# Attention on Trainium2: the own unit's mask multiplied into the exponentials by GpSimd and VectorE, in place of mask products on TensorE

## The chip, the cores and the metric

The kernel runs on the 8 cores of one Trainium2 chip. Each core has five engines with a queue of their own: TensorE (PE, with its weight loads PEld), VectorE (DVE), ScalarE (ACT), GpSimd (POOL) and SyncE (SP). The metric is the device time of the slowest core, in microseconds; the median of the runs counts. Each core takes one of the 8 prompt sequences (2048 tokens) and 16 of the 128 sample sequences (4 tokens each).

## The reference

One inference step of two layers: retention and a SwiGLU FFN, then sliding-window attention and a SwiGLU FFN. The change lies in the prompt's attention. There are 16 query heads in 4 groups, 4 key/value heads of width 64, and blocks of 128 tokens; a query reads its own position and the 128 before it, that is the block before and its own block, each masked to a triangle:

```python
    i = jnp.arange(SWA_BLOCK)[:, None]
    j = jnp.arange(2 * SWA_BLOCK)[None, :]
    d = SWA_BLOCK + i - j                    # query pos - key pos
    mask = (d >= 0) & (d <= WINDOW) & ((n > 0) | (j >= SWA_BLOCK))
    s = jnp.einsum('bnqhgd,bnkhd->bnhgqk', q, k).astype(F32) * (SWA_HEAD_DIM ** -0.5)
    s = jnp.where(mask[None, :, None, None], s, -jnp.inf)
    p = jax.nn.softmax(jnp.concatenate([s, sink], axis=-1), axis=-1)[..., :-1]
    return jnp.einsum('bnhgqk,bnkhd->bnqhgd', p.astype(v.dtype), v)
```

The sink is one learned score per head. Queries and keys are RMS-normalized per head and rotated first.

## The kernel before

Four stages follow each other on each core: retention (64 steps, to about 710 us of the profiled span), the first FFN, attention (about 1190 to 1417), and the second FFN with the sample tokens' attention in its first part. Each engine has a hand-written program (`pe_swa`, `act_swa`, `dve_swa`, `pool_swa` for attention); its instructions run in the order written, and engines wait for each other by semaphores (`wait_ge` on a named signal and a key). Nothing is reordered.

Attention runs over 16 tiles of 128 queries (`n_`), one round each. A round treats two head pairs (`m` = 0, 1; a pair is two key/value heads with 4 query heads each) and for each pair one or two units: the key block before (`n_` - 1, absent for tile 0) and the own one (`n_`). `units` lists them in that order. For a pair and a unit:

- `pe_scores` (line 839) makes the transposed scores, keys on the partitions and 2 x 4 x 128 queries in two PSUM banks, by one product per half, on 64 rows each. For both units together it first issues the four score products, then four more products that add the mask: the identity matrix times `band`, a constant of 0 and -1e30 in two triangles (index 0 for the block before, 1 for the own block). Signal `s_ps` follows each unit's mask products.
- `act_exp` (line 1320) turns the scores into `pT` = exp(scores / 8) in bf16, 128x1024 per unit. There are four `pT` buffers.
- `pe_pv` (line 855) multiplies `pT` with `vaug`, the values and a column of ones that gives the denominators. It waits for `pT` of both units.
- `dve_on` divides by the denominator and the sink into `o_n`; `pe_out`, `act_out`, `pe_omm` and `dve_om` transpose it, multiply by the output weights and add to the residual `X`.

In the same round the next tiles are prepared: `pe_kv` and `pe_q2` project tile `n_` + 2; `dve_front_q` and `dve_front_k` multiply projections by cosine and sine tables (`qa`, `qb`); `pool_rot` (line 1946) combines them in two GpSimd instructions on `qa`, `qb`; `dve_norm_qk` (line 1693) scales the rotated rows into `kd` and `q_r`, with two operands from SBUF; `pe_ftr` (line 817) transposes `kd` and `q_r` of tile `n_` + 1, and `act_ftr` copies them out as `kT`, `qT`.

The order on the queues around the change:

- TensorE (`pe_swa`, line 890): scores of pair 0, `pe_out` of the tile before, `pe_kv`, `pe_omm` of the tile before, scores of pair 1, `pe_ftr`, PV of pair 0, one half of `pe_q2`, PV of pair 1, a norm's transposes, the other half of `pe_q2`.
- VectorE (`dve_swa`, line 1738): `dve_front_q`, `dve_front_k`, `dve_norm_qk`, `dve_om`, `dve_on` of pair 0 and of pair 1, a norm.
- GpSimd (`pool_swa`, line 1955): `pool_tab` (the next tables), `pool_rot`, in tiles 14 and 15 a weight load for the second FFN, and `pool_rs` (one column for a norm).
- ScalarE (`act_swa`, line 1337): exponential of the first unit of pair 0, `act_out`, exponential of the second unit, copies and small work for the next tile, both exponentials of pair 1, `act_ftr`, a norm, squares of the next q projection.

Of the kernel before, what the change touches and what calls it, by code (L numbers as in the profile page):

```python
# [10 lines left out]
ALU = mybir.AluOpType  # L11
# [134 lines left out]
qa qb fss kd q_r kf dn0 dn1 o_n  # L146
tab rot
sn_ps pn pnm oacc ck_ps kTc s2_ps pc pcm av_ps dsb dln dex osn
init pinit esk""".split()
DMAS = """gainT cid band cmask nmask kcol epsc rowmask s0in0 s0in1 sso0 sso1 spo w0 w1 w2 w3 w4 w5 scos ssin gq esink esinkp  # L150
kso vso ks2 vs2o kpo vpo yo kc0 kc1 kc2 kc3 vc0 vc1 vc2 vc3 dec0 dec1 sdec0 sdec1""".split()

# [5 lines left out]
def build_consts():  # L158
    c = {}
    lg = _ret_lg()  # L160
    inv = (np.float32(1.0) / np.power(np.float32(10000.0), np.linspace(0.0, 1.0, RDK // 2, dtype=np.float32))).astype(np.float32)
    pos = np.concatenate([np.arange(SEQ, dtype=np.float32),
                          np.tile(np.float32(PAST) + np.arange(TS, dtype=np.float32), NB)]).astype(np.float32)
    ang = (inv[:, None] * pos[None, :]).astype(np.float32)
    c["c_rcos"] = np.cos(ang).astype(np.float32)
    c["c_rsin"] = np.sin(ang).astype(np.float32)
    i = np.arange(128, dtype=np.float32)
    diff = i[None, :] - i[:, None]
    decT = np.zeros((128, RH, 128), np.float32)
    for h in range(RH):  # L170
        decT[:, h, :] = np.where(diff >= 0, np.exp(-(i[:, None] + 1.0) * lg[h]), 0.0)
    c["c_decT"] = decT.astype(np.float32)
    tt = np.tile(np.arange(TS, dtype=np.float32), NB)
    epsc = np.zeros((128, 2 * RH), np.float32)
    for h in range(RH):
        epsc[:, h] = EPS * np.exp(-2.0 * (i + 1.0) * lg[h])
        epsc[NS:, RH + h] = EPS * np.exp(-2.0 * (tt + 1.0) * lg[h])
    c["c_epsc"] = epsc
    kcol = np.zeros((128, 2 * RH), np.float32)
    for h in range(RH):  # L180
        kcol[:, h] = np.exp((127.0 - i) * lg[h])
        kcol[:NS, RH + h] = np.exp((TS - 1.0 - tt) * lg[h]) / 16.0
    c["c_kcol"] = kcol
    bj = np.arange(NS) // TS
    tj = (np.arange(NS) % TS).astype(np.float32)
    same = (bj[:, None] == bj[None, :])
    dd = tj[None, :] - tj[:, None]
    sdec = np.zeros((NS, RH, NS), np.float32)
    for h in range(RH):
        sdec[:, h, :] = np.where(same & (dd >= 0), np.exp(-(tj[:, None] + 1.0) * lg[h]), 0.0) / 16.0  # L190
    c["c_sdec"] = sdec
    c["c_rowmask"] = np.stack([np.roll(bj[:, None] == np.arange(NB)[None, :], 32 * k_, axis=0) for k_ in range(2)], -1).astype(np.float32)
    c["c_ident"] = np.eye(128, dtype=np.float32)
    sinv = (np.float32(1.0) / np.power(np.float32(10000.0), np.arange(0, HD, 2, dtype=np.float32) / np.float32(HD))).astype(np.float32)
    spos = np.zeros((128, NT + 1), np.float32)
    for b in range(NT):
        spos[:, b] = b * 128 + np.arange(128)
    spos[:NS, NT] = np.float32(PAST) + tt
    sang = (spos[:, :, None] * sinv[None, None, :]).astype(np.float32)
    c["c_scos"] = np.cos(sang).astype(np.float32)  # L200
    c["c_ssin"] = np.sin(sang).astype(np.float32)
    kk = np.arange(128)
    bm = np.zeros((128, 2, 128), np.float32)
    bm[:, 0, :] = np.where(kk[:, None] >= kk[None, :], 0.0, -1e30)
    bm[:, 1, :] = np.where(kk[:, None] <= kk[None, :], 0.0, -1e30)
    c["c_band"] = bm
    c["c_cmask"] = (kk[:, None] >= np.arange(TS)[None, :]).astype(np.float32)
    c["c_nmask"] = (same & (dd >= 0)).astype(np.float32)
    return c
# [6 lines left out]
class Step:  # L216
# [622 lines left out]
    def pe_scores(self, e, n_, m, pairs):  # L839
        s, b = self.sig, self.b  # L840
        e.wait_ge(s["ktT"], n_)
        e.wait_ge(s["qT"], n_)
        e.wait_ge(s["band"], 0)
        us = list(zip(self.units(n_), pairs[2 - len(self.units(n_)):]))
        for kb, pair in us:
            ps = self.two(e, ("s", n_, m, kb), pair, "pT", (n_, m, kb))
            for hf in range(2):
                e.mm(ps[:, hf, :], b[f"kT{kb % 3}"][hf * 64:(hf + 1) * 64, m, :], b[f"qT{n_ % 2}"][hf * 64:(hf + 1) * 64, 4 * m:4 * m + 4, :], True, False)
        for kb, pair in us:
            ps = self.pr(pair)  # L850
            for hf in range(2):
                o = e.mm(ps[:, hf, :], b["ident"], b["band"][:, 1 if kb == n_ else 0, :].unsqueeze(1).broadcast_to([128, 4, 128]), False, True)
            o.then_inc(s["s_ps"], (n_, m, kb))

    def pe_pv(self, e, n_, m, pair):
        s, b = self.sig, self.b
        us = self.units(n_)
        for kb in us:
            e.wait_ge(s["pT"], (n_, m, kb))
            e.wait_ge(s["vaug"], kb)  # L860
        e.wait_ge(s["init"], "vaug")
        ps = self.two(e, ("pv", n_, m), pair, "o_n", (n_, m))
        for hf in range(2):
            pv = ps[:, hf, 0:260].rearrange("p (a b) -> p a b", a=4)
            for g in range(4):
                for i, kb in enumerate(us):
                    o = e.mm(pv[:, g, :], b[f"pT{self.pti[(n_, m, kb)]}"][:, hf, g, :], b[f"vaug{kb % 4}"][:, 2 * m + hf, :], i == 0, i == len(us) - 1)
        o.then_inc(s["pv_ps"], (n_, m))
# [468 lines left out]
    def act_swa(self, e):  # L1337
        s, b = self.sig, self.b
        e.wait_ge(s["esink"], 0)
        e.act(b["esink"], b["esink"], AF.Exp).then_inc(s["esk"], 0)  # L1340
        e.wait_ge(s["esinkp"], 0)
        e.act(b["esinkp"], b["esinkp"], AF.Exp).then_inc(s["esk"], 1)
        self.act_kv(e, 1)
        self.act_sqq(e, 1)
        for n_ in range(NT):
            us = self.units(n_)
            self.act_exp(e, n_, 0, us[:1])
            if n_ > 0:
                self.act_out(e, n_ - 1)
            self.act_exp(e, n_, 0, us[1:])  # L1350
            if n_ + 2 <= NT:
                self.act_kv(e, n_ + 2)
            if n_ + 1 <= NT:
                self.act_rs(e, n_ + 1)
            self.act_nsq(e, *self.norm_at(n_))
            self.act_exp(e, n_, 1, us)
            if n_ + 1 <= NT:
                self.act_ftr(e, n_ + 1)
            self.act_nhb(e, *self.norm_at(n_))
            if n_ + 2 <= NT:  # L1360
                self.act_sqq(e, n_ + 2)
# [370 lines left out]
    def dve_om(self, e, n_):  # L1732
# [2 lines left out]
        e.wait_ge(s["om_ps"], n_)  # L1735
        e.tt(x, x, flat(self.r2("om", n_)), ALU.add).then_inc(s["fx"], ("om", n_))

    def dve_swa(self, e):
        self.dve_front_k(e, 1)
        for n_ in range(NT):  # L1740
            if n_ + 1 <= NT:
                self.dve_front_q(e, n_ + 1)
            if n_ + 2 <= NT:
                self.dve_front_k(e, n_ + 2)
            if n_ + 1 <= NT:
                self.dve_norm_qk(e, n_ + 1)
            if n_ > 0:
                self.dve_om(e, n_ - 1)
            self.dve_on(e, n_, 0)
            self.dve_on(e, n_, 1)  # L1750
            if n_ > 0:
                self.dve_norm(e, *self.norm_at(n_ - 1))
# [202 lines left out]
    def pool_swa(self, e):  # L1955
        s, b = self.sig, self.b
        self.load_piece(e, self.pno["fg10"])
        for n_ in range(NT):
            if n_ + 2 <= NT:
                self.pool_tab(e, n_ + 2)  # L1960
            self.pool_rot(e, n_ + 1)
            if n_ == NT - 2:
                self.load_piece(e, self.pno["fu10"])
            if n_ == NT - 1:
                self.load_piece(e, self.pno["fo10"])
            self.pool_rs(e, *self.norm_at(n_))
        self.loaded = self.pno["fo10"]
        e.wait_ge(s["ft_ps"], ("q", NT))
        e.wait_ge(s["kf"], NT)
        for q in range(4):  # L1970
            if q == 2:
                e.wait_ge(s["pv_ps"], (NT - 1, 1))
            e.dma(b[f"kc{q}"], self.din["ck"][4 * q:4 * q + 4].rearrange("b k d -> k b d")).then_inc(s[f"kc{q}"], q)
            e.dma(b[f"vcc{q}"], self.din["cv"][4 * q:4 * q + 4].rearrange("b k d -> k b d")).then_inc(s[f"vc{q}"], q)
            if q == 1:
                for t in range(11, NT):
                    self.pool_rs(e, 3, t)
        self.loaded = self.pno["fg11"]
        self.load_piece(e, self.loaded)
        self.pool_rs(e, 3, NT)  # L1980
# [235 lines left out]
```

## Time and profile before

| what | value |
|---|---|
| median of 3 runs (lowest to highest) | 1918.19 us (1915.78 to 2264.33) |
| the profiled execution's own time | 1919.52 us |
| its span on the slowest core (core 4) | 1918.0 us |
| spans of the 8 cores | 1906.5 to 1918.0 us |
| TensorE busy (share of the span) | 1827.3 us (95%) |
| VectorE, ScalarE, GpSimd busy | 1055.1, 761.1, 352.7 us |
| mean granted TensorE clock, core 4 | 0.992 |

A row of the order of time reads: start in us, length in us, engine, line of the kernel, operation, what is written from what, how many instructions were merged, and in brackets how long the engine had been idle and what ended that. Line numbers of rows are those of small helpers (L87 is every matmul, L90 every transpose, L93 every activation, L96 every tensor-tensor instruction), so an instruction is known by its tiles. Matmuls are pipelined: the time between the starts of two groups says more than the length of one. In a table of stretches each engine has its busy share or time and the number of instructions; the granted clock of TensorE is 1.00 at 2.4 GHz and 0.50 at 1.2 GHz.

### The profile page before, as it was taken

How to read it: one execution, taken by the hardware profiler on the slowest of the kernel's cores; microseconds unless marked ns; L12 is line 12 of the kernel's file. 1: busy time of each engine (PE TensorE's matmuls, PEld its weight loads, DVE VectorE, ACT ScalarE, POOL GpSimd, SP SyncE). 2: the span in 40 equal slices, each digit the busy share in tenths (PEclk: the TensorE clock that was granted, in tenths of full speed). 3: DMA queues.
4: the chain of work that ended last, by engine and by line, in shares of the span. 5: the costliest groups of instructions: out<-in, count | busy, mean ns of one | idle time of the engine just before them, and what ended most of it. 6: DMA issues, size and time to landing. Idle time of an engine off the chain costs nothing.

```text
span 1918.0 us, 31041 instructions; the slowest of 8 cores (1906.5 to 1918.0 us)
## 1 busy us (share of the span) xinstructions
PE 1827.3 (95%) x10656; PEld 868.2 (45%) x10850; DVE 1055.1 (55%) x1454; ACT 761.1 (40%) x1248; POOL 352.7 (18%) x529
## 2 busy tenths in 40 slices
PE   3889999999999999999999998999999999999998
PEld 1444444444444444444444444555544444444444
DVE  2577677767677863333333457677754333433444
ACT  2765555555567750111111145677764211011110
POOL 3332222322232320000000013334331000000000
PEclk9999999999999999999999999999999999999999
DMA  9943663573583451814113043000043244030313
GB/s 183 205 129 96 158 156 117 143 171 111 140 169 115 128 123 24 126 26 66 23 28 50 1 66 55 13 2 1 4 73 45 44 66 66 1 50 1 50 44 138
DMA packets 103833, 153.89 MB, mean 80 GB/s; under 512 B 6464, under 2 KB 56640, under 8 KB 103616
## 3 DMA queue, kind: packets, MB, share of 16 engines
q0 software_dynamic: 59920, 59.91, 23.0%
q1 hardware_dynamic: 43760, 91.97, 14.9%
q8 instruction: 91, 1.49, 0.3%
q14 instruction: 62, 0.51, 0.1%
HBM read 167.08 MB, written 48.76 MB: 113 GB/s over the span
## 4 chain that ended last, share of the span: by engine, by line
PE 86%; DMA 5%; issue 3%; DVE 3%; ACT 2%; POOL 1%; DVEq 0%; SPq 0%; ACTq 0%; POOLq 0%
PE ps L87 83%; PE ps L90 3%; DMA wt<-w_ret_in 1%; DMA ss_out<-S 1%; DVE X L96 1%; DMA S<-state 1%; ACT hb L93 1%; DMA wt<-w_ffn_in 1%; DMA X<-xp 1%; DVE HT L96 0%; DVE S L102 0%; POOL small L96 0%; ACT gated L93 0%; POOL qa L96 0%; DVE gated L102 0%
## 5 line engine op out<-in xcount | busy, mean ns | idle before, releaser
L87 PE MATMUL ps<-HT,wt 128*128 128x512 bf16 (+1 forms) x4085 | 763.4, 343 | 18.0 <-DMA wt<-w_ret_in 9.1
L87 PEld LDWEIGHTS ps<-HT,wt 128*128 128x128 bf16 x4160 | 350.7, 98 | 410.6 <-issue 28.6
L96 DVE TENSOR_TENSOR X<-X,ps 128x1024 f32<-128x1024 f32 (+1 forms) x306 | 354.2, 1160 | 103.0 <-PE ps L87 99.0
L93 ACT ACTIVATE sgl<-ps 128x512 bf16<-128x512 f32 (+2 forms) x188 | 109.5, 582 | 746.0 <-PE ps L87 743.6
L96 DVE TENSOR_TENSOR aT<-sgl,ps 128x512 bf16<-128x512 bf16 (+2 forms) x188 | 125.8, 669 | 487.3 <-ACT sgl L93 487.3
L87 PE MATMUL ps<-wt,HT 128*128 128x512 bf16 (+1 forms) x1433 | 340.4, 383 | 15.6 <-DMA wt<-w_ret_in 6.8
L87 PE MATMUL ps<-wt,aT 128*128 128x512 bf16 (+1 forms) x1469 | 322.9, 380 | 3.9 <-DVE aT L96 1.8
L87 PEld LDWEIGHTS ps<-wt,aT 128*128 128x128 bf16 (+1 forms) x1496 | 140.3, 99 | 170.3 <-issue 9.8
L87 PEld LDWEIGHTS ps<-wt,HT 128*128 128x128 bf16 (+1 forms) x1496 | 134.9, 99 | 161.8 <-issue 34.2
L102 DVE SCALAR_TENSOR_TENSOR Sf<-Sf,ps 128x1024 f32<-128x1024 f32 x60 | 73.1, 1219 | 95.1 <-PE ps L87 90.7
L87 PE MATMUL ps<-wt,oTg 128*128 128x512 bf16 x494 | 119.7, 379 | 1.0
L117 POOL DMA_DIRECT2D wt<-w_ffn_in x24 | 21.8, 913 | 516.3 <-PE ps L87 516.0
L96 DVE TENSOR_TENSOR HT<-ps,gainT 128x1024 bf16<-128x1024 bf16 (+1 forms) x68 | 80.4, 1186 | 29.9 <-PE ps L90 17.8
L96 POOL TENSOR_TENSOR small<-small 128x1 f32<-128x1 f32 (+1 forms) x136 | 80.8, 594 | 23.9 <-POOL small L99 13.0
L93 ACT ACTIVATE hb<-X,small 128x1024 bf16<-128x1024 f32 (+1 forms) x68 | 78.0, 1149 | 17.0 <-POOL small L96 16.8
L102 DVE SCALAR_TENSOR_TENSOR S<-S,ps 128x1024 f32<-128x1024 f32 x64 | 78.1, 1220 | 4.9 <-PE ps L87 3.3
L87 PEld LDWEIGHTS ps<-wt,oTg 128*128 128x128 bf16 x512 | 50.1, 98 | 60.4 <-issue 0.2
L93 ACT ACTIVATE hb<-X 128x1024 bf16<-128x1024 f32 (+1 forms) x66 | 69.3, 1049 | 17.2 <-DVE X L96 15.9
L93 ACT ACTIVATE pT<-ps 128x1024 bf16<-128x1024 f32 x62 | 61.9, 1023 | 35.0 <-PE ps L87 35.0
L96 POOL TENSOR_TENSOR qa<-qa,qb 128x640 f32<-128x640 f32 (+1 forms) x34 | 51.6, 1540 | 123.1 <-DVE qb L96 123.1
L93 ACT ACTIVATE vc<-ps 128x512 bf16<-128x512 f32 x64 | 38.2, 597 | 86.3 <-PE ps L87 83.5
L99 POOL TENSOR_SCALAR small<-small 128x1 f32<-128x1 f32 (+1 forms) x68 | 19.0, 280 | 286.9 <-ACT hb L93 284.0
(146 smaller groups left out, 1666.2 us busy)
## 6 DMA issues: line engine op xcount, KB each, us to landing
S<-state SPq DMA_DIRECT2D x64, 512.0 KB, 3.6
ss_out<-S SPq DMA_DIRECT2D x64, 512.0 KB, 3.0
wt<-w_ffn_in POOLq DMA_DIRECT2D x16, 1024.0 KB, 15.2
X<-xp SPq DMA_DIRECT2D x16, 512.0 KB, 11.3
wt<-w_ret_in POOLq DMA_DIRECT2D x8, 1024.0 KB, 14.5
wt<-w_ffn_out POOLq DMA_DIRECT2D x8, 1024.0 KB, 12.5
yp<-X SPq DMA_DIRECT2D x16, 512.0 KB, 2.7
wt<-w_ffn_in POOLq DMA_DIRECT2D x8, 768.0 KB, 11.5
```

The source lines that it names most:

```text
L87: return Done(self.raw and self.raw.matmul(out, lhsT=lhsT, rhs=rhs, start=start, stop=stop))
L90: return Done(self.raw and self.raw.transpose(out=out, in_=in_, identity=ident))
L93: return Done(self.raw and self.raw.activation(out=out, in_=in_, func=func, **kw))
L96: return Done(self.raw and self.raw.tensor_tensor(out=out, in0=in0, in1=in1, op=op))
L99: return Done(self.raw and self.raw.tensor_scalar(out=out, in0=in0, scalar1=s1, scalar2=None, op0=op0))
L102: return Done(self.raw and self.raw.scalar_tensor_tensor(out=out, in0=in0, scalar=scalar, in1=in1, op0=op0, op1=op1))
L117: return Done(self.raw and self.raw.dma_start(out=out, in_=in_))
```

## The change

The own unit's triangle becomes a constant of 1 and 0 in `band[:, 1]`, and its two mask products per pair go. `pe_scores` issues the own unit first (`order` is `units` reversed), with its signal right behind its two score products, then the unit before with two mask products as they were. `act_swa` makes the exponentials in the same new order. A new function `mask` multiplies the own unit's `pT` in place by the triangle, 128x1024 in bf16 with the triangle broadcast over the 8 heads: GpSimd does it for pair 0, behind `pool_rot`, and VectorE for pair 1, behind `dve_om`. `pe_pv` waits for it by two new signals, `pmp` and `pmd`.

```diff
--- before.py
+++ after.py
@@ -146,7 +146,7 @@
 qa qb fss kd q_r kf dn0 dn1 o_n
 tab rot
 sn_ps pn pnm oacc ck_ps kTc s2_ps pc pcm av_ps dsb dln dex osn
-init pinit esk""".split()
+init pinit esk pmp pmd""".split()
 DMAS = """gainT cid band cmask nmask kcol epsc rowmask s0in0 s0in1 sso0 sso1 spo w0 w1 w2 w3 w4 w5 scos ssin gq esink esinkp
 kso vso ks2 vs2o kpo vpo yo kc0 kc1 kc2 kc3 vc0 vc1 vc2 vc3 dec0 dec1 sdec0 sdec1""".split()
 
@@ -202,7 +202,7 @@
     kk = np.arange(128)
     bm = np.zeros((128, 2, 128), np.float32)
     bm[:, 0, :] = np.where(kk[:, None] >= kk[None, :], 0.0, -1e30)
-    bm[:, 1, :] = np.where(kk[:, None] <= kk[None, :], 0.0, -1e30)
+    bm[:, 1, :] = kk[:, None] <= kk[None, :]
     c["c_band"] = bm
     c["c_cmask"] = (kk[:, None] >= np.arange(TS)[None, :]).astype(np.float32)
     c["c_nmask"] = (same & (dd >= 0)).astype(np.float32)
@@ -841,16 +841,22 @@
         e.wait_ge(s["ktT"], n_)
         e.wait_ge(s["qT"], n_)
         e.wait_ge(s["band"], 0)
-        us = list(zip(self.units(n_), pairs[2 - len(self.units(n_)):]))
-        for kb, pair in us:
+        for kb, pair in zip(self.order(n_), pairs):
             ps = self.two(e, ("s", n_, m, kb), pair, "pT", (n_, m, kb))
             for hf in range(2):
-                e.mm(ps[:, hf, :], b[f"kT{kb % 3}"][hf * 64:(hf + 1) * 64, m, :], b[f"qT{n_ % 2}"][hf * 64:(hf + 1) * 64, 4 * m:4 * m + 4, :], True, False)
-        for kb, pair in us:
-            ps = self.pr(pair)
+                o = e.mm(ps[:, hf, :], b[f"kT{kb % 3}"][hf * 64:(hf + 1) * 64, m, :], b[f"qT{n_ % 2}"][hf * 64:(hf + 1) * 64, 4 * m:4 * m + 4, :],
+                         True, kb == n_)
+            if kb == n_:
+                o.then_inc(s["s_ps"], (n_, m, kb))
+        if n_ > 0:
+            ps = self.r2("s", n_, m, n_ - 1)
             for hf in range(2):
-                o = e.mm(ps[:, hf, :], b["ident"], b["band"][:, 1 if kb == n_ else 0, :].unsqueeze(1).broadcast_to([128, 4, 128]), False, True)
-            o.then_inc(s["s_ps"], (n_, m, kb))
+                o = e.mm(ps[:, hf, :], b["ident"], b["band"][:, 0, :].unsqueeze(1).broadcast_to([128, 4, 128]), False, True)
+            o.then_inc(s["s_ps"], (n_, m, n_ - 1))
+
+    def order(self, n_):
+
+        return self.units(n_)[::-1]
 
     def pe_pv(self, e, n_, m, pair):
         s, b = self.sig, self.b
@@ -858,6 +864,7 @@
         for kb in us:
             e.wait_ge(s["pT"], (n_, m, kb))
             e.wait_ge(s["vaug"], kb)
+        e.wait_ge(s["pmd" if m else "pmp"], n_)
         e.wait_ge(s["init"], "vaug")
         ps = self.two(e, ("pv", n_, m), pair, "o_n", (n_, m))
         for hf in range(2):
@@ -1343,7 +1350,7 @@
         self.act_kv(e, 1)
         self.act_sqq(e, 1)
         for n_ in range(NT):
-            us = self.units(n_)
+            us = self.order(n_)
             self.act_exp(e, n_, 0, us[:1])
             if n_ > 0:
                 self.act_out(e, n_ - 1)
@@ -1735,6 +1742,15 @@
         e.wait_ge(s["om_ps"], n_)
         e.tt(x, x, flat(self.r2("om", n_)), ALU.add).then_inc(s["fx"], ("om", n_))
 
+    def mask(self, e, n_, m, sig):
+
+
+        s, b = self.sig, self.b
+        e.wait_ge(s["pT"], (n_, m, n_))
+        e.wait_ge(s["band"], 0)
+        pT = b[f"pT{self.pti[(n_, m, n_)]}"].rearrange("p h g q -> p (h g) q")
+        e.tt(pT, pT, b["band"][:, 1, :].unsqueeze(1).broadcast_to([128, 8, 128]), ALU.mult).then_inc(s[sig], n_)
+
     def dve_swa(self, e):
         self.dve_front_k(e, 1)
         for n_ in range(NT):
@@ -1746,6 +1762,7 @@
                 self.dve_norm_qk(e, n_ + 1)
             if n_ > 0:
                 self.dve_om(e, n_ - 1)
+            self.mask(e, n_, 1, "pmd")
             self.dve_on(e, n_, 0)
             self.dve_on(e, n_, 1)
             if n_ > 0:
@@ -1959,6 +1976,7 @@
             if n_ + 2 <= NT:
                 self.pool_tab(e, n_ + 2)
             self.pool_rot(e, n_ + 1)
+            self.mask(e, n_, 0, "pmp")
             if n_ == NT - 2:
                 self.load_piece(e, self.pno["fu10"])
             if n_ == NT - 1:
```

## Rows read from the trace of the kernel before

**Rows 1.** Attention's rounds: busy us of PE, PEld, DVE, ACT, POOL; clock, DMA share, GB/s
```profile
1195.00:1405.00 210.00, 204.61 (x1626) 104.62 (x1655) 154.38 (x268) 151.27 (x240) 79.53 (x116) 0.99 0.08 13
```

**Rows 2.** Chain that ended last, one round: start us, length us, what
```profile
1287.17 0.45 PE ps L90 x8
...
1297.98 0.56 PE ps L90 x10
1298.54 0.49 PE ps L87 x16
...
1301.24 0.45 PE ps L90 x8
```

**Rows 3.** Mask products: all by their tile (ns), then order of time
```profile
L87 PE MATMUL ps<-band,ident x124: 379/379/634, 1191.5 to 1408.1; 128*128 128x512 bf16 x124
...
1289.81 1.04 PE L87 MATMUL ps<-band,ident 128*128 128x512 bf16 x4
1290.69 0.61 PE L90 MATMUL ps<-ident,o_n 128*128 128x128 bf16 x8
```

**Rows 4.** Order of time, VectorE in that round
```profile
1295.35 0.43 DVE L96 TENSOR_TENSOR kd<-qa,sst 128x256 bf16<-128x256 f32 x1 [0.28 <-POOL qa L96]
1295.69 1.28 DVE L96 TENSOR_TENSOR q_r<-qa,sst 128x512 bf16<-128x512 f32 x2
1296.90 1.21 DVE L96 TENSOR_TENSOR X<-X,ps 128x1024 f32<-128x1024 f32 x1
1299.14 0.17 DVE L96 TENSOR_TENSOR dn<-ps,esink 128x8 f32<-128x8 f32 x1 [1.03 <-PE ps L87]
```

**Rows 5.** Order of time, GpSimd in that round
```profile
1292.21 3.04 POOL L96 TENSOR_TENSOR qa<-qa,qb 128x640 f32<-128x640 f32 x2 [8.28 <-DVE qb L96]
1295.95 0.51 POOL L99 TENSOR_SCALAR small<-small 128x1 f32<-128x1 f32 x1 [0.70 <-ACT hb L93]
```

**Rows 6.** Groups by line (busy us, mean ns), or by tile (min/median/max ns)
```profile
L96 POOL TENSOR_TENSOR qa<-qa,qb 128x640 f32<-128x640 f32 x32 | 48.6, 1541 | 113.8 <-DVE qb L96 113.8
L96 POOL TENSOR_TENSOR tabs<-gq,scos 128x64 f32<-128x64 f32 x32 | 10.1, 317 | 0.0
L96 POOL TENSOR_TENSOR qr<-ta,tb x32: 1257/1524/1586, 34.3 to 632.5; 128x512 bf16<-128x512 f32 x32
L96 DVE TENSOR_TENSOR pn<-pn,nmask x1: 685/685/685, 1445.1 to 1445.1; 64x1024 bf16<-64x1024 bf16 x1
```

**Rows 7.** VectorE's small copy and GpSimd in retention; GpSimd's one-element instruction
```profile
L105 DVE COPY qpad<-qk_s x64: 152/170/1125, 64.1 to 684.9; 128x8 bf16<-128x8 bf16 x64
...
436.04 1.03 DVE L105 COPY qpad<-qk_s 128x8 bf16<-128x8 bf16 x1
...
435.51 3.02 POOL L96 TENSOR_TENSOR qr<-ta,tb 128x512 bf16<-128x512 f32 x2 [2.94 <-DVE tb L96]
...
L99 POOL TENSOR_SCALAR small<-small x68: 216/223/754, 7.2 to 1503.3; 128x1 f32<-128x1 f32 x64, 64x1 f32<-64x1 f32 x4
```

**Rows 8.** Chain that ended last, round 0
```profile
1196.88 1.30 DVE q_r L96 x2
1198.18 0.24 issue
```

**Rows 9.** Busy time by stretches of 1 us; the clock is third from the end
```profile
1181.00:1182.00 1.00, 0.23 (x5) 0.26 (x6) 1.00 (x3) 0.38 (x1) 1.00 (x2) 1.00 0.41 23
...
1406.00:1407.00 1.00, 0.15 (x2) 0.12 (x2) 0.61 (x1) 1.00 (x2) 1.00 (x2) 1.00 0.00 0
...
1408.00:1409.00 1.00, 0.78 (x3) 0.34 (x3) 0.51 (x2) 1.00 (x3) 1.00 (x2) 0.50 0.00 0
...
1443.00:1444.00 1.00, 0.00 (x0) 0.00 (x0) 0.00 (x0) 0.99 (x2) 0.92 (x2) 1.00 0.00 0
...
1445.00:1446.00 1.00, 0.97 (x8) 0.97 (x10) 0.95 (x2) 0.92 (x1) 1.00 (x3) 0.54 0.23 20
...
1447.00:1448.00 1.00, 1.00 (x4) 0.34 (x3) 1.00 (x1) 0.14 (x1) 0.54 (x1) 0.50 1.01 116
```

## The prediction and its working

> **What bounds the kernel now.** I read the views in this order: busy time by stretch, to find where the change acts; the chain of waits through one attention round, for what sets its length; the order of time on each engine in that round, for what stands close behind; and then, over the whole kernel, rows that price what the round does not yet hold. In the attention stage TensorE is busy 97% of the time [rows 1]. The chain shows why: from one end of the second head pair's PV products (1287.17, where eight transposes follow) to the next (1301.24) it runs on TensorE alone [rows 2], and 1301.24 - 1287.17 = 14.07 us is a round. So a product taken out is worth its whole duration, until another loop becomes as long.
>
> That loop is near. It starts at the same end of PV: VectorE normalizes, scales the next tile's projections, GpSimd rotates them (its two instructions end at 1292.21 + 3.04 = 1295.25 [rows 5]), VectorE makes `kd` and `q_r` (1295.35 to 1296.97 [rows 4]), and TensorE transposes `q_r` in the ten transposes at 1297.98 [rows 2]. `q_r` is ready only about 1 us before TensorE takes it.
>
> **Removed.** Four band products stand between 1289.81 and 1290.69, so one takes 0.22 us; the stage has 124 [rows 3]. The change keeps two per head pair for 15 tiles, 60, and removes 64: 4 in a round, 0.88 us, 14 us in all. TensorE's own work in a round falls to 14.07 - 0.88 = 13.19 us.
>
> **Moved.** The own unit's scores and exponential come first. TensorE issues the same products, no DMA moves, and ScalarE has the same instructions; its first exponential of a pair waits for two score products where it waited for six products. That is earlier, and no engine waits longer for it: I cost it at nothing. GpSimd's weight loads in rounds 14 and 15 and its small norm work stand behind the new mask and start one mask later; what needs them comes a tile or a stage later. If that cover went, the price would be one mask's length, once for a load.
>
> **Added on VectorE.** One product of 128x1024 in bf16 from SBUF per round. The nearest row is `pn` times its mask, the same width and types on 64 partitions: 0.69 us [rows 6]. It stands between the residual add, which ends at 1298.11, and the wait for the first PV, over at 1299.14 [rows 4]: 1.03 us of idle time hide it. PV of the second pair, which needs it, starts about 2 us after the first (1298.54 against some 1300.7 on the chain [rows 2]). If the cover were gone it would cost at most 0.69 us a round.
>
> **Added on GpSimd.** The same product, with no such row on GpSimd. Its two-input instructions take 0.317 us for 64 elements and 1.541 us for 640 [rows 6]: 2.125 ns an element and 0.18 us. So 1024 elements take 0.18 + 2.18 = 2.36 us. Those rows are f32; half the price per element because of bf16 would make 1.27 us, and the lengthening by a quarter that `qr` shows between its shortest and its longest (1257 to 1586 ns [rows 6]) 3.0 us. I take 2.36, nearest to the plain rows. It stands right behind the rotation, and PV of the first pair waits for it. `pT` is there long before, so it starts when the rotation ends. Behind the mask in GpSimd's queue stand the norm's small work and the next tables, which are wanted a round later. Behind TensorE's new waits stand half of the next q projection, the second pair's PV and the norm's transposes, and VectorE's `o_n` and ScalarE's squares wait for those: a late mask shifts the loop as a whole.
>
> **What it does to `kd` and `q_r`.** This decides the case. Both read two SBUF operands, and they become ready to run at the moment when GpSimd starts the mask. The trace has no VectorE product of two SBUF operands that starts inside a long GpSimd instruction. It shows the two engines in each other's way in both directions, though [rows 7]. A copy of 8 elements takes 152 ns at best and 170 in the median, but 1030 at 436.04: GpSimd ran two `qr` instructions from 435.51, 3.02 us together, and the copy ended near 437.06, when the first of them was over. And GpSimd's one-element instruction, 223 ns in the median, took 0.51 us at 1295.95 [rows 5], while `q_r` ran. So I take it that the later one waits for the whole of the other.
>
> The SBUF — State Buffer page of the Trainium skill says so outright (section Who interferes with whom): a VectorE instruction with two SBUF inputs contends with a GpSimd instruction that reads SBUF, and whichever issues first holds the shared pair for the entire instruction. By that rule the sum is the one below, near 1950; were it not to hold for these two, it would be the first rival's, near 1908; no row here shows it for a product.
>
> Who is first: GpSimd's consecutive instructions overlap a little (two of 1.541 us in 3.04 us, so 0.04 us), and `kd` starts 0.10 us after the rotation's end. So the mask goes first, by 0.14 us.
>
> **The sum.** The loop, from one end of PV to the next: to the end of the rotation 1295.25 - 1287.17 = 8.08; the mask 2.36 - 0.04 = 2.32; `kd` and `q_r` 1.62; handover to TensorE 0.24, as in round 0 [rows 8]; `q_r`'s transposes, PV, half the q projection, PV, 1301.24 - 1298.09 = 3.15 (two of the ten transposes, 0.11 us, are `kd`'s). Together 15.41 us, 1.34 more than 14.07. Rounds 1 to 14: 18.8 us. In round 0 the chain already passes through `q_r` [rows 8], so it takes the whole mask, 2.3 us, and the removed products give nothing. Round 15 has other waits, and I count nothing. That is 21 us.
>
> Then the clock. In each such round TensorE would idle 15.41 - 13.19 = 2.2 us, in two pieces around `kd`'s transposes. Three comparable stretches are in the trace [rows 9]: after 1443, where no product runs, the granted clock is 0.54 at 1445 and still 0.50 at 1447; after 1406 (busy 0.15) it is 0.50 at 1408; after 1181 (busy 0.23, with transposes between) it stays at 1.00 all along. Three microseconds at half the clock (1.2 for 2.4 GHz) lose 1.5 us of work, and they come just when TensorE resumes on the loop. I take it for half the rounds: 14 x 0.5 x 1.5 = 10.5 us.
>
> The profiled execution took 1919.5 us, its span 1918.0. 1919.5 + 21 + 10.5 = 1951. The profiled execution is 1.3 us above the median of the runs, 1918.2, so a median of **1950 us**, 1.7% slower.
>
> **Rivals.**
> 1. The other side: nothing blocks. `kd` and `q_r` run beside the mask. Then the loop through `q_r` is 8.08 + 1.72 + 0.24 + 3.15 = 13.19 us, the one through the mask 8.08 + 2.32 + 0.24 + 2.70 (PV to PV, 1298.54 to 1301.24) = 13.34, TensorE's work 13.19. A round becomes 13.34, 0.73 shorter, 10 us over 14 rounds: 1909 in the profiled execution, 1908 as a median. For it: no VectorE product of two SBUF operands is seen waiting. Against it: both readings of rows 7. It decides from a mask of about 1 us: 14.07 - 8.08 - 1.62 - 0.24 - 3.15 = 0.98, below which even a blocking mask loses nothing.
> 2. The clock falls in every round, or the mask takes 3.0 us. All rounds at half the clock: 14 x (1.34 + 1.5) + 2.3 = 42 us, 1960 as a median. A mask of 3.0 us adds 0.64 x 15 = 10 us to the forecast, also 1960. For it: the longest stall in rows 9 did fall. Against it: the row at 1181.
> 3. VectorE is first. `kd` and `q_r` keep their place, and the mask starts when they end: 8.08 + 1.72 + 2.36 + 0.24 + 2.70 = 15.10, 14 x 1.03 + 2 = 16 us, 1935, and up to 1945 with the clock. For it: the lead is only 0.14 us.
> 4. The mask is twice as fast as its f32 rows, 1.27 us, and blocks: 14.32 a round, 3.5 us and 1 in round 0: 1923.
>
> **How the numbers follow.** Mask first, with the clock at full in some rounds: 0.40, between 1938 and 1956. Rival 2: 0.30, all of it above 1956.6. Rival 3: 0.10. Rival 1: 0.15. Rival 4: 0.05. 1950 is that of the first. Its own range is 1938 to 1956. The signs are mixed, so the range that should hold 8 in 10 reaches from rival 1 to rival 2, 1907 to 1966. 2% is 38.4 us, about what a measurement of this kernel can tell from no change: faster by that is out of reach, as 14 us is all that is removed (0.02 of rival 1's share, for what I have not seen); slower by that is rival 2 and 0.02 at the upper edge of the forecast's case, 0.32; the rest is 0.66.
>
> **What would show it.** The round's length on the chain: 15.4 us and more, against 13.3 for rival 1. `kd` lasting some 2.7 us in place of 0.42, or starting as late, with the mask beside it; if the mask lasts near 4 us with `kd` at 0.42, VectorE was first. The mask's own duration, 2.36 us. TensorE idle before `kd`'s and `q_r`'s transposes, released by VectorE, about 2.2 us a round. The granted clock of the stage, 1.0 or below. VectorE's mask at 0.69 us with no one waiting for it. The prediction is wrong if VectorE's products do not wait for GpSimd, or if bf16 makes GpSimd's product short.

## The result and the profile after

| what | before | after |
|---|---|---|
| median | 1917.45 us | 1955.4 us (1949.2 to 2005.2, 4 runs) |
| ratio of times, 95% interval | 1 | 1.0186 [1.0172, 1.02] |
| profiled execution; its span (slowest core) | 1919.52; 1918.0 us | 1949.2; 1947.7 us |
| span of core 1 in both | 1910.1 us | 1947.7 us |
| spans of the 8 cores | 1906.5 to 1918.0 us | 1943.8 to 1947.7 us |
| mean granted TensorE clock of the cores | 0.991 to 0.994 | 0.981 to 0.984 |

The kernel is 1.86% slower. In one run of each kernel (2264.33 and 2005.2 us) the cores of one die were slower at a lower granted clock, and the ratio leaves these two out: it gives 0.0186 x 1917.45 = 35.7 us, where the two medians, which hold them, differ by 38.0.

A round is measured here from the start of the eight `q_r` transposes to the next such start, in the order of time of TensorE, on core 1 of both. The fourteen middle rounds took 198.1 us before (14.07 in most) and 232.7 after: 34.6 us more. After, they fall into two kinds: four of 15.62 to 15.77, ten of 16.64 to 17.15. Three of the four (rounds 2, 7 and 8) ran at a clock of 1.00 throughout; round 1 began at the low clock that round 0 left behind, as it did before the change (mean clock 0.87, before 0.90). The ten long rounds (3 to 6 and 9 to 14) are long on every core, but for round 3 on core 6. Round 0 went from 16.66 to 18.49.

Busy time by stretch, the kernel after, the stretch of [rows 1] with the same columns:

```profile
1195.00:1405.00 210.00, 187.48 (x1384) 92.50 (x1385) 161.83 (x242) 131.49 (x200) 91.04 (x114) 0.91 0.02 3
```

TensorE is busy 89% of the stretch where it was 97%, and its clock is 0.91 where it was 0.99. An idle engine and a slower one are two separate losses.

The order of time of one round at the full clock (the counterpart of [rows 4] and [rows 5]; other engines and instructions left out):

```profile
1304.10 3.04 POOL L96 TENSOR_TENSOR qa<-qa,qb 128x640 f32<-128x640 f32 x2 [8.16 <-DVE qb L96]
...
1307.09 2.12 POOL L96 TENSOR_TENSOR pT<-pT,band 128x1024 bf16<-128x1024 bf16 x1
1307.24 2.25 DVE L96 TENSOR_TENSOR kd<-qa,sst 128x256 bf16<-128x256 f32 x1 [0.28 <-POOL qa L96]
...
1309.42 1.28 DVE L96 TENSOR_TENSOR q_r<-qa,sst 128x512 bf16<-128x512 f32 x2
1309.64 0.27 PE L90 MATMUL ps<-ident,kd 128*128 128x128 bf16 x2 [0.63 <-DVE kd L96]
...
1310.62 1.21 DVE L96 TENSOR_TENSOR X<-X,ps 128x1024 f32<-128x1024 f32 x1
1310.96 0.61 PE L90 MATMUL ps<-ident,q_r 128*128 128x128 bf16 x8 [1.04 <-DVE q_r L96]
...
1311.75 0.68 DVE L96 TENSOR_TENSOR pT<-pT,band 128x1024 bf16<-128x1024 bf16 x1
...
1311.98 0.65 PE L87 MATMUL ps<-vaug,pT 128*128 128x65 bf16 x16 [0.41 <-DVE X L96]
```

The mask starts at 1307.09, `kd` 0.15 us later. `kd`, 0.43 us long before, lasts 2.25 us: to 1309.49, 0.28 us after the mask's end at 1309.21. `q_r` and the residual add `X` follow in VectorE's queue. TensorE stands idle three times: 0.63 us for `kd`, 1.04 for `q_r`, and 0.41 for `X`, together 2.08 us. The third wait is the one that I had not seen. `pe_omm` leaves the output product of the tile before in the PSUM pair `z`, `X` reads it out, and `pe_pv` of the first pair writes its result into the same pair. Before, in the round of [rows 4], this PV stood in the order of time at:

```profile
1298.38 0.65 PE L87 MATMUL ps<-vaug,pT 128*128 128x65 bf16 x16
```

`X` had ended at 1298.11, only 0.27 us earlier.

By tile over all rounds (min/median/max in ns, first and last start):

```profile
L96 DVE TENSOR_TENSOR kd<-qa,sst x17: 424/2256/2265, 1176.0 to 1441.4; 128x256 bf16<-128x256 f32 x16, 64x256 bf16<-64x256 f32 x1
...
L96 POOL TENSOR_TENSOR pT<-pT,band x16: 2105/2119/2130, 1192.4 to 1441.3; 128x1024 bf16<-128x1024 bf16 x16
L96 DVE TENSOR_TENSOR pT<-pT,band x16: 677/679/684, 1195.9 to 1446.9; 128x1024 bf16<-128x1024 bf16 x16
```

The median of `kd` is 2256 ns, so it waits in nearly every round. The chain of waits through the same round (counterpart of [rows 2]), from the key/value and output products to the end of PV of the second pair:

```profile
1302.76 5.20 PE ps L87 x24
...
1308.00 1.42 issue
...
1309.44 0.58 issue
1310.02 0.68 DVE q_r L96
1310.70 1.14 DVE X L96
1311.84 0.14 issue
1311.98 2.86 PE ps L87 x40
```

Before, a round ran through TensorE alone; now it crosses `q_r` and `X`. The 1.42 us of "issue" from 1308.00 is where `kd` was held: the chain has no name for that wait, since no signal ended it, and so it goes back to TensorE's products and not to the rotation and the mask.

In the next round TensorE's clock falls. Busy time in stretches of 1 us (columns as in [rows 9]):

```profile
1325.00:1326.00 1.00, 0.27 (x2) 0.13 (x2) 1.00 (x3) 1.00 (x3) 0.79 (x2) 1.00 0.00 0
1326.00:1327.00 1.00, 0.27 (x4) 0.30 (x4) 1.00 (x2) 0.35 (x2) 1.00 (x4) 0.87 0.03 8
1327.00:1328.00 1.00, 0.99 (x13) 0.76 (x12) 1.00 (x2) 0.16 (x1) 0.49 (x2) 0.50 0.00 0
...
1329.00:1330.00 1.00, 1.00 (x4) 0.45 (x3) 0.72 (x3) 0.90 (x1) 0.00 (x0) 0.50 0.00 0
1330.00:1331.00 1.00, 1.00 (x6) 0.40 (x5) 0.23 (x1) 0.00 (x0) 0.00 (x0) 0.92 0.00 0
1331.00:1332.00 1.00, 1.00 (x26) 0.91 (x24) 0.16 (x1) 0.60 (x1) 0.00 (x0) 1.00 0.00 0
```

After two stretches with TensorE 27% busy it works at 0.50 (1.2 GHz) through PV and a part of the q projection, and is back at 1.00 by 1331. In the clock's column this is a loss, in TensorE's it is not: the engine counts as busy while it works at half the clock.

### The profile page after: what moved, and what is told of

It reads as the page before. It is cut to its first block, busy times and chain, and to the rows that moved or that the text cites. A ratio compares the mean times of both kernels' runs of the same rounds, so it can differ in the third digit from the quotient of the medians.

```text
span 1947.7 us, 31203 instructions; the slowest of 8 cores (1943.8 to 1947.7 us)
## 1 busy us (share of the span) xinstructions
PE 1844.8 (95%) x10786; PEld 867.7 (45%) x10786; DVE 1094.0 (56%) x1470; ACT 764.6 (39%) x1248; POOL 384.2 (20%) x545
## 4 chain that ended last, share of the span: by engine, by line
PE 87%; DVE 4%; issue 3%; DMA 3%; ACT 2%; POOL 0%; DVEq 0%; SPq 0%; ACTq 0%; POOLq 0%
PE ps L87 84%; PE ps L90 3%; DVE X L96 2%; DMA wt<-w_ret_in 1%; DMA ss_out<-S 1%; DVE q_r L96 1%; ACT hb L93 1%; DMA S<-state 1%; DMA X<-xp 0%; DVE HT L96 0%; DVE S L102 0%; POOL small L96 0%; ACT pT L93 0%; ACT gated L93 0%; DVE gated L102 0%
## 5 line engine op out<-in xcount | busy, mean ns | idle before, releaser
L87 PE MATMUL ps<-wt,HT 128*128 128x512 bf16 (+1 forms) x1496 | 359.6, 390 | 12.9 <-DMA wt<-w_ret_in 8.0
L117 POOL DMA_DIRECT2D wt<-w_ffn_in x24 | 21.8, 912 | 516.0 <-PE ps L87 515.7
L93 ACT ACTIVATE S0b<-S 128x1024 bf16<-128x1024 f32 x64 | 67.1, 1049 | 3.1 <-DMA S<-state 2.9
## 6 DMA issues: line engine op xcount, KB each, us to landing
X<-xp SPq DMA_DIRECT2D x16, 512.0 KB, 12.7
```

Source lines behind the costliest of these rows:

```text
L87: return Done(self.raw and self.raw.matmul(out, lhsT=lhsT, rhs=rhs, start=start, stop=stop))
L93: return Done(self.raw and self.raw.activation(out=out, in_=in_, func=func, **kw))
L117: return Done(self.raw and self.raw.dma_start(out=out, in_=in_))
```

## The experiments

Each is an edit of the changed kernel, with its ratio to the kernel before on the same chip. What was expected stands as it was written ahead of the run. Theory A was, from the first of them on: a GpSimd instruction that reads SBUF holds VectorE's instructions with two SBUF operands until it ends; the loop runs through the rotation, `kd`, `q_r`, `X` and PV; and the clock adds its part.

**1. No mask on GpSimd.** The first pair's own unit is left without its triangle.

```diff
-        e.wait_ge(s["pmd" if m else "pmp"], n_)
+        if m:
+            e.wait_ge(s["pmd"], n_)
...
-            self.mask(e, n_, 0, "pmp")     (GpSimd)
```

> The changed kernel without GpSimd's mask (pair 0's own triangle is left out; VectorE's mask stays). Theory A (GpSimd's mask holds VectorE's kd and q_r, and with them the loop): the loop without it is 8.08 us to the rotation's end, 2.86 for kd, q_r and the residual add, 0.15 handover, 2.86 for PV, half the q projection, PV: 13.95 us a round, no idle time of 2 us, clock at 1.00, kd back at 0.42 us: 1914 to 1918 us. Rival B (VectorE's mask or the new order costs something of its own): rounds above 14.1 us, 1920 or more. Rival C (nothing but TensorE's work is left): 13.2 us a round, 1907 us.

Ratio 0.9976 [0.9965, 0.9986], most rounds 13.95 us. The chain of waits for one round, from the rotation to the end of PV of the second pair:

```profile
1289.28 3.05 POOL qa L96 x2
...
1293.36 0.68 DVE q_r L96
1294.04 1.14 DVE X L96
1295.19 0.14 issue
1295.32 0.65 PE ps L87 x16
...
1296.02 2.17 PE ps L87 x23
...
1303.22 3.04 POOL qa L96 x2
```

The whole loss goes with the mask on GpSimd. The chain is the loop itself: rotation 3.04, from its end to PV 3.00 (`kd`, `q_r`, `X`), to the end of PV of the second pair 2.87, then through VectorE's division, norm and front products to the next rotation 5.03: 13.94 us. So four products fewer per round (0.88 us) give only 14.07 - 13.95 = 0.12 us in most rounds. Some rounds gain more, and the mean of the fourteen falls from 14.17 to 13.88, by 0.29 us (core 4 of both).

**2. Half the mask** (four of eight heads of the first pair; the other four are left without their triangle). If `kd` is held until the mask ends, a round must shrink by as much as the mask.

```diff
-            self.mask(e, n_, 0, "pmp")
+            self.mask(e, n_, 0, "pmp", 4)     # 4 of 8 heads
```

> The changed kernel with GpSimd's mask on four of the eight heads (the other four heads of pair 0 keep no own triangle). Theory A: the mask takes about 1.15 us in place of 2.12, kd ends 0.97 us earlier, the undisturbed round of 15.77 becomes 14.8 us, TensorE idles 1.6 us in it and the clock rarely falls: 1927 to 1934 us. Rival H (a fixed price of the extra instruction or wait on GpSimd's queue): 1945 to 1955.

Ratio 1.0053 [1.0037, 1.0068], median 1924.8 us, rounds of 14.81. That is 2 us below the expected times, with a kernel before that was 2.4 us faster on this chip (1915.05) than in the first comparison. By tile:

```profile
L96 DVE TENSOR_TENSOR kd<-qa,sst x17: 426/1290/1294, 1181.1 to 1419.5; 128x256 bf16<-128x256 f32 x16, 64x256 bf16<-64x256 f32 x1
...
L96 POOL TENSOR_TENSOR pT<-pT,band x16: 1142/1152/1172, 1197.5 to 1419.4; 128x512 bf16<-128x512 bf16 x16
```

The mask is 2119 - 1152 = 967 ns shorter, `kd` 2256 - 1290 = 966 ns, the round 15.77 - 14.81 = 0.96 us. One to one, so `kd` ends with the mask.

**3. The mask ahead of the rotation**, so that neither `kd` nor `q_r` meets it:

```diff
+            self.mask(e, n_, 0, "pmp")
             self.pool_rot(e, n_ + 1)
-            self.mask(e, n_, 0, "pmp")
```

> The changed kernel with GpSimd's mask ahead of the rotation in its queue. The mask runs while VectorE has products with one operand in PSUM. Theory A: kd is at 0.42 us again; the mask starts when the first exponential is over, some 3.8 us after PV's end, and takes 2.12, so the rotation starts near 5.9 in place of 5.0: 13.95 + 0.9 = 14.85 us a round, 1926 to 1934 us. Rival D (the cost is GpSimd's length alone, wherever the mask stands in its queue): no change to the changed kernel, 1950 to 1956. Rival E (the cost is PV's wait for a late mask, not kd): 1908 to 1918, as the mask is now early.

Ratio 1.0067 [1.0043, 1.0091], rounds of 14.92. Order of time, GpSimd and VectorE:

```profile
1283.97 2.12 POOL L96 TENSOR_TENSOR pT<-pT,band 128x1024 bf16<-128x1024 bf16 x1 [7.04 <-ACT pT L93]
1286.05 3.02 POOL L96 TENSOR_TENSOR qa<-qa,qb 128x640 f32<-128x640 f32 x2
...
1289.18 0.44 DVE L96 TENSOR_TENSOR kd<-qa,sst 128x256 bf16<-128x256 f32 x1 [1.76 <-POOL qa L96]
```

`kd` has its 0.44 us again, and GpSimd's mask costs 0.97 us a round instead of 1.82: it now delays the rotation, as an instruction in a queue, because the exponential that it waits for comes too late to let it end before the rotation could start.

**4. An instruction that only writes, in the mask's place.** This separates "reads SBUF" from "is long":

```diff
-            self.mask(e, n_, 0, "pmp")
+            self.fill(e, n_)          # e.memset(pT, 1.0).then_inc(s["pmp"], n_)
```

> GpSimd's mask is replaced by an instruction of the same queue place that only writes: it sets the own unit's exponentials of the first pair to 1 (so that unit's weights are left out of the result), and reads nothing. It tells whether kd and q_r wait for GpSimd's reading or for any long GpSimd instruction. Theory A (it is the shared reading side that is held): kd keeps 0.42 us though it starts beside the GpSimd instruction, rounds near 13.95 us if the GpSimd instruction is below about 3 us, 1912 to 1918. Rival B (any long GpSimd instruction holds VectorE's two-operand instruction until its end): kd is lengthened to the end of that instruction, and a round is 13.95 plus that instruction's length less 0.3 us; with a length near 1 us 14.65 us and 1922 to 1926.

Ratio 0.9985 [0.9974, 0.9997], most rounds 13.94. Order of time:

```profile
1305.27 3.04 POOL L96 TENSOR_TENSOR qa<-qa,qb 128x640 f32<-128x640 f32 x2 [7.17 <-DVE qb L96]
...
1308.24 0.96 POOL L108 MEMSET pT<- 128x1024 bf16 x1
...
1308.41 0.43 DVE L96 TENSOR_TENSOR kd<-qa,sst 128x256 bf16<-128x256 f32 x1 [0.28 <-POOL qa L96]
```

`kd` starts inside the GpSimd instruction, lasts 0.43 us and ends 0.36 us ahead of it. In experiment 2 a GpSimd instruction of nearly the same length (1.15 us) held it; this one does not. It is the reading that counts.

**5. The mask behind `q_r`.** GpSimd waits for `q_r`, so VectorE is first, as in rival 3:

```diff
             self.pool_rot(e, n_ + 1)
+            e.wait_ge(self.sig["q_r"], n_ + 1)
             self.mask(e, n_, 0, "pmp")
```

> The changed kernel with GpSimd's mask waiting for q_r of the next tile, so that VectorE's two-operand products go first. Theory A: kd is at 0.42 us, the mask ends 8.08 + 1.72 + 0.1 + 2.12 = 12.0 us after PV's end, PV of pair 0 waits for it, 12.0 + 0.24 + 2.86 = 15.1 us a round; TensorE idles 1.9 us in one piece, so the clock may fall in some rounds: 1934 to 1948 us, VectorE's own mask held for up to a microsecond. Rival: the wait itself is costly, at or above the changed kernel, 1955 or more.

Ratio 1.0111 [1.0095, 1.0127], most rounds 15.25 and three of 16.92. Order of time, then VectorE's mask by tile:

```profile
1282.76 3.03 POOL L96 TENSOR_TENSOR qa<-qa,qb 128x640 f32<-128x640 f32 x2 [5.15 <-DVE qb L96]
...
1284.87 0.42 DVE L96 TENSOR_TENSOR qa<-ps,tabs 128x256 f32<-128x256 f32 x1 [0.86 <-ACT vaug L93]
...
1287.45 1.21 DVE L96 TENSOR_TENSOR X<-X,ps 128x1024 f32<-128x1024 f32 x1
...
1287.73 2.12 POOL L96 TENSOR_TENSOR pT<-pT,band 128x1024 bf16<-128x1024 bf16 x1 [1.94 <-DVE q_r L96]
...
1288.67 1.73 DVE L96 TENSOR_TENSOR pT<-pT,band 128x1024 bf16<-128x1024 bf16 x1
```

```profile
L96 DVE TENSOR_TENSOR pT<-pT,band x16: 684/1826/1831, 1195.5 to 1432.5; 128x1024 bf16<-128x1024 bf16 x16
```

VectorE's mask, both operands in SBUF, starts inside GpSimd's mask and goes from 0.68 to 1.83 us in the median (1.73 here). `X`, one operand in PSUM, does not show this by its own 1.21 us, since it started before GpSimd's mask; but GpSimd's mask, which started inside `X`, kept its 2.12 us. And VectorE's product for `qa`, one operand in PSUM, starts inside the rotation and takes 0.42 us, as long as `kd`, of the same size, takes alone. With one operand in PSUM neither engine was held, whichever came first; with both in SBUF the later one was. So the number of SBUF operands decides.

**6. Both masks on VectorE**, the first pair's ahead of `dve_front_k`, where VectorE is idle and GpSimd rotates:

```diff
+            self.mask(e, n_, 0, "pmp")        (VectorE, ahead of dve_front_k)
...
-            self.mask(e, n_, 0, "pmp")        (GpSimd)
```

> Both masks on VectorE: pair 0's ahead of the k part of the next tile's front, where VectorE idled 0.86 us. Theory A: 0.68 us fits the idle time, GpSimd has nothing new, loop 13.95: 1914 to 1919 us. Rival F (each VectorE mask is on the loop): 14 x 0.68 = 10 us more, 1924 to 1930.

Ratio 1.0015 [1.0005, 1.0025], most rounds 14.39 to 14.41: 0.45 us more than expected. Order of time:

```profile
1290.03 3.49 POOL L96 TENSOR_TENSOR qa<-qa,qb 128x640 f32<-128x640 f32 x2 [8.16 <-DVE qb L96]
1291.20 0.92 DVE L96 TENSOR_TENSOR pT<-pT,band 128x1024 bf16<-128x1024 bf16 x1
```

It works in the other direction too. VectorE's mask waits some 0.24 us (0.92 against 0.68) for the first rotation instruction; the second one is held behind it, and the rotation takes 3.49 us in place of 3.04. The rotation lies on the loop, so its 0.45 us are the round's.

The same kernel ran once more, on another chip. Its label speaks of PV first, but the order of PV was not changed, so it says nothing on that order.

> Both masks on VectorE as in the third run, once more for its trace: rounds of 14.4 us; GpSimd's second rotation instruction longer by about 0.45 us than the first, because VectorE's mask stands in front of it.

Its one time was 1918.63 us, its rounds 14.40; the longest rotation instruction took 2002 ns, 446 more than the median (1556). It repeats experiment 6.

**7. The idle time filled.** The share of the clock by itself: nine products that nobody reads keep TensorE at work while it waits.

```diff
+        if n_ > 1:
+            for _ in range(5):                # 4 more ahead of the wait for q_r
+                e.mm(self.bk(b0), b["ident"], b["qT0"][:, 0:4, :], True, True)
         e.wait_ge(s["kd"], n_)
```

> The changed kernel, with nine products of 128x512 that nobody reads in TensorE's idle time, five ahead of kd's transposes and four ahead of q_r's: about 1.9 of the 2.2 us. Theory A with the clock: the granted clock stays at 1.00 in attention, every round is 15.8 us as the undisturbed ones are, and ten rounds give back 1.2 us each: 1940 to 1946 us. Rival G (the 17 us rounds are long for another reason than the clock): 1950 to 1956, or more where the products come late.

Ratio 1.0128 [1.0108, 1.0148], rounds of 15.8 on average. The products stand ahead of the transposes of tile 2 and of all later ones. Busy time by stretch:

```profile
1195.00:1405.00 210.00, 201.37 (x1532) 100.21 (x1533) 170.87 (x251) 140.25 (x214) 100.95 (x124) 0.98 0.03 6
```

TensorE does more work and the kernel is (1.0186 - 1.0128) x 1917 = 11 us faster than the changed one. In rounds 2 to 14 the clock is 1.00 and no round is above 16.00 us; round 1 still took 17.02, at a clock of 0.83. `kd` is held as before (2257 ns in the median). So about 11 us of the loss were the clock's. The other runs fit: with 1.28 us of idle TensorE a round in experiment 2 and 1.40 in experiment 3 the clock stayed at 1.00 in rounds 2 to 14; with 1.72 in experiment 5 it fell in two of these; with about 2 in the changed kernel in ten.

**8. Only the second pair by VectorE, and PV earlier.** The first pair's triangle is added by products as in the kernel before, the second pair's is multiplied by VectorE, and GpSimd has no mask. PV of the second pair is also put ahead of the half q projection, which would shorten the loop by the time of those products:

```diff
+            if kb == n_ and m == 0:           # two mask products, first pair
...
             self.pe_pv(e, n_, 0, z)
+            self.pe_pv(e, n_, 1, y)
             if n_ + 2 <= NT:
                 self.pe_q2(e, n_ + 2, 0, x)
-            self.pe_pv(e, n_, 1, y)
```

> Pair 0's own triangle stays with products on TensorE, only pair 1's is multiplied, by VectorE; PV of pair 1 moves ahead of the first half of the q projection. TensorE's work is 13.19 + 0.44 = 13.63 us a round. Theory A: PV ends 1.67 us earlier in the loop, the next tile's q projection arrives later by some 0.85 us net, the loop is 13.95 - 0.8 = 13.1, so TensorE bounds again: 13.6 us a round, 1908 to 1914 us. Rival I (the later q projection gives all of it back): 13.95 or more, 1914 to 1920.

Ratio 1.0042 [1.0027, 1.0057], rounds of 14.50: both theories had it lower. The chain of waits shows why:

```profile
1290.31 6.25 PE ps L87 x30
...
1296.84 1.03 ACT pT L93
1297.86 0.24 issue
1298.10 2.37 PE ps L87 x24
```

PV of the second pair needs the last exponential of its round, whose scores TensorE made just before. The q projection between the two PV had covered that exponential; without it TensorE waits for ScalarE.

**9. The same without the swap of PV.**

> The changed kernel, but the first pair's own triangle is added by two mask products again (60 fewer products become 30 fewer... two of the four per round come back), and only the second pair's triangle is multiplied, by VectorE; GpSimd has no mask, and the order on TensorE is the changed kernel's (the PV of the second pair stays behind the half q projection). Theory A (the loop end of PV, rotation, kd, q_r, residual add, PV of 8.08 + 2.86 + 0.15 + 2.86 = 13.95 us is the bound, TensorE's own work 13.63): rounds of 13.95 us, 1912 to 1917, a ratio of 0.997 to 0.999 to the kernel before. Rival B (the run with the PV swapped was slow because of the two products or VectorE's mask, not because of the swapped PV): rounds of 14.3 to 14.5 as in that run, 1919 to 1923, a ratio above 1.001.

Ratio 0.9984 [0.9975, 0.9994], most rounds 13.93 to 13.96. So the swap was what cost 0.55 us a round in experiment 8. This version computes everything and is, by 0.16%, faster than the kernel before; its interval leaves 1 out, barely. It comes to the loop of experiment 1, but less far from TensorE's own work than expected (14.07 - 0.44 = 13.63 us). The own unit's mask products now stand between the score products of the two units, and from the first scores to `pe_out` TensorE takes 1.62 us where it took 1.41 before (1289.28 to 1290.69). That makes some 13.84 us; two rounds took 13.85. In the others PV starts 0.14 us after `X`, as in experiment 1:

```profile
1292.53 1.22 DVE L96 TENSOR_TENSOR X<-X,ps 128x1024 f32<-128x1024 f32 x1
...
1293.89 0.65 PE L87 MATMUL ps<-vaug,pT 128*128 128x65 bf16 x16
...
1298.85 0.39 PE L87 MATMUL ps<-qT,kT 64*128 64x512 bf16 x2
...
1300.47 0.61 PE L90 MATMUL ps<-ident,o_n 128*128 128x128 bf16 x8
```

## Why the prediction was right or wrong, step by step

- **Removed products.** Their size was right, their worth was not. TensorE's own work did fall, but the loop behind it stood at 13.95 us, not at the 13.19 of the prediction. The step that failed is the sum of the loop, where `q_r`'s transposes lead straight to PV. `X` stands behind `q_r` on VectorE and PV waits for it: from the rotation's end to PV 3.00 us where I had 1.72 + 0.24 + 0.45 = 2.41, and PV to PV 2.87 for 2.70. Together 0.76 us. Both were there to be read. The 2.70 counts from 1298.54 [rows 2], where the chain lets PV begin; in the order of time PV begins at 1298.38, which gives 2.86. And `X` ended at 1298.11 [rows 4], 0.27 us before that; 0.14 us pass from the end of `X` to PV where PV waits for it (experiments 1 and 9), so the cover was 0.13 us, not 1. That is the 0.12 us which the removed products were worth in most rounds.
- **Moved order at nothing.** Borne out as far as the rounds show it: experiments 1 and 9 keep the new order, and their rounds are those of the loop. TensorE waits in these rounds, so a small cost of the order on TensorE would be hidden; no run has the order alone.
- **VectorE's mask.** 0.68 us for 0.69 predicted, and VectorE is still idle for some 0.3 us before it takes the result of PV. Hidden.
- **GpSimd's mask.** 2.12 us for 2.36. Half the mask took 1.15 us, so an element costs (2119 - 1152) / 512 = 1.89 ns, against 2.125 for the f32 rows of [rows 6]: a tenth less, far from rival 4's half. No run tells whether that tenth comes from bf16 or from the broadcast triangle.
- **`kd` and `q_r` held, mask first.** Right in both: `kd` starts 0.15 us after the mask and lasts 2.26 us where 0.42 was its length; `q_r` keeps its 1.28 us and is late only because it stands behind `kd`. The extrapolation from an 8-element copy and a one-element instruction [rows 5, 7] to whole products held. Experiments 2, 4 and 5 show what it depends on: on GpSimd reading, on both operands of VectorE lying in SBUF, and on the GpSimd instruction's length. The rule of the SBUF — State Buffer page of the Trainium skill (section Who interferes with whom), that whichever issues first holds the shared pair for the entire instruction, agrees with these rows, in both directions.
- **The sum of a round.** 15.41 predicted, 15.71 in the four shorter rounds (15.77 on the chain's round). Two errors met: too much for the mask and for `kd` (mask 0.24 shorter; `kd` ends 0.28 us after the mask, not a whole 0.43: 0.15), too little for the loop (0.76). 15.41 - 0.39 + 0.76 = 15.78. That the two errors partly cancelled is luck; the mechanism did not need it.
- **The clock.** The mechanism was right, its size too small: ten of fourteen rounds and not half, at 16.98 - 15.71 = 1.27 us and not 1.5: 12.7 us for 10.5. Experiment 7 gives 11. Half the rounds was a choice between three rows that disagreed, so part of that nearness is luck.
- **The ends.** Round 0 lost 1.8 us for 2.3. The last interval went from 14.86 to 16.43 us on core 1, but it was 16.55 on core 4 before, and 16.49 in experiment 1, which has no mask on GpSimd. I do not put it on the change.

The sum: 14 x (15.71 - 14.15) = 21.8 us of waits (14.15 is the mean before), 12.7 of clock, 1.8 in round 0: 36.3 us, against 35.7 by the ratio. The span of core 1 grew by 37.6 us, and the last interval, 1.6 us longer there, is in it. Predicted were 18.8 + 10.5 + 2.3 = 31.6. So 1950 was 5 us short of 1955.4.

**The rivals.** Rival 1 fell with `kd`, and it had the same error in its loop: even without any blocking its 13.34 us could not have been reached, since experiment 1 has no mask on GpSimd at all and takes 13.95. The point from which it was to decide, a mask of about 1 us, was wrong for the same reason: a mask of 1.15 us cost 14.81 - 14.07 = 0.74 us a round, and at one to one the loss ends near 2.12 - (15.77 - 14.07) = 0.42 us. Rival 2 was the nearest: ten rounds of fourteen where it had all. Rival 3 fell with the order on the engines; set up in experiment 5, it gave rounds of 15.25 for 15.10. Rival 4 fell with 2.12 us.

What stays open: why rounds 2, 7 and 8 kept the full clock. Up to the point where the clock falls in most of the others, TensorE had waited the same 0.63 us for `kd` and 1.04 us for `q_r` there; that they are the same three on all eight cores speaks against chance, but no run was made to tell them apart.

## What to carry to other kernels

When work is taken off the engine that bounds a round, walk the next loop instruction by instruction through every queue, and at each product ask who last held its PSUM and its buffers: the residual add between `q_r` and PV turned 0.88 us of removed products into 0.12 in most rounds, 0.29 on the mean. Work given to GpSimd that reads SBUF belongs beside VectorE instructions with an operand in PSUM; beside one with two SBUF operands, the later of the two waits for nearly all that is left of the other. And price a new idle piece of TensorE twice, as waiting and as clock: here the second was about a third of the loss.

## What the runs showed that I had not expected

A held VectorE instruction does not start from nothing when GpSimd ends: `kd` ended 0.28 us after the mask, 0.15 less than its own length, in the whole and in the half mask. Nor is it always GpSimd that holds VectorE: two GpSimd instructions in a row let a waiting VectorE instruction in between, and the second of them waited 0.45 us for it (experiment 6). And work that nobody reads, put where TensorE waits, paid: nine products a round made the changed kernel 11 us faster, though still slower than the kernel before.
